# A decoder block on eight cores: x's first four tiles loaded singly, constants and high powers later, three tables one to three units later

**Profile.** One profiled execution on the slowest core, in us unless ns is written; L12 is line 12 of the kernel. 1 busy time (PEld: TensorE's weight loads), 2 busy tenths in 40 slices (PEclk: granted clock), 3 DMA queues, 4 the chain that ended last, 5 costly groups with the idle time before them and its releaser, 6 DMA issues.

```text
span 752.2 us, 6953 instructions; the slowest of 8 cores (747.8 to 752.2 us)
## 1 busy us (share of the span) xinstructions
PE 575.5 (77%) x2836; PEld 210.1 (28%) x2836; DVE 172.8 (23%) x432; ACT 71.0 (9%) x149; POOL 112.4 (15%) x140
## 2 busy tenths in 40 slices
PE   4997699999999979995866666666666666666665
PEld 2552244443544433322211111111111111111111
DVE  2780028991495381101000000000000000000001
ACT  1411011201112511102000000000000000000000
POOL 4829743501740000000000000000000000000000
PEclk9999799999999989999899999999999999999999
DMA  8999895799799899999999999999999999999995
GB/s 248 336 330 330 229 338 200 205 329 305 203 349 335 229 334 349 345 347 325 344 345 347 338 335 345 342 348 334 342 340 342 345 337 338 342 344 336 346 345 182
DMA packets 45614, 238.47 MB, mean 317 GB/s; under 512 B 13708, under 2 KB 14766, under 8 KB 17934
## 3 DMA queue, kind: packets, MB, share of 16 engines
q1 hardware_dynamic: 43360, 235.42, 93.4%
q0 software_dynamic: 560, 1.51, 0.7%
q10 hardware_dynamic: 1664, 1.11, 0.6%
HBM read 235.41 MB, written 0.52 MB: 314 GB/s over the span
## 4 chain that ended last, share of the span: by engine, by line
DMA 59%; PE 25%; DVE 7%; POOL 4%; SPq 2%; issue 1%; ACT 1%; DVEq 0%; POOLq 0%
DMA w_raw<-wstream 57%; PE main L952 12%; PE main L945 9%; DMA x<-x_t 2%; PE side L1062 2%; SPq L364 1%; PE side L1052 1%; DVE chain_tmp L326 1%; DVE chain_tmp L328 1%; DVE h L733 1%; SPq L372 1%; DVE chain_tmp L327 1%; DVE block_states L329 0%; DVE block_states L330 0%; PE side L1088 0%
## 5 line engine op out<-in xcount | busy, mean ns | idle before, releaser
L952 PE MATMUL main<-w_raw,h_own 128*64 128x512 f32 x832 | 201.2, 610 | 62.4 <-DMA w_raw<-wstream 62.4
L952 PE MATMUL main<-w_raw,relu_squared 128*64 128x512 f32 x512 | 125.0, 611 | 71.0 <-DMA w_raw<-wstream 71.0
L945 PE MATMUL main<-h,w_raw 128*128 128x512 f32 (+1 forms) x320 | 126.2, 550 | 12.0 <-DVE h L733 10.3
L952 PEld LDWEIGHTS main<-w_raw,h_own 128*64 128x64 f32 x832 | 53.4, 138 | 188.0 <-issue 108.3
L945 PEld LDWEIGHTS main<-h,w_raw 128*128 128x128 f32 x320 | 59.0, 193 | 76.9 <-issue 73.4
L952 PEld LDWEIGHTS main<-w_raw,relu_squared 128*64 128x64 f32 x512 | 32.3, 137 | 163.0 <-DMA w_raw<-wstream 111.5
L823 DVE TENSOR_TENSOR out_by_gain<-main,gain_wide 128x512 f32<-128x512 f32 x4 | 2.8, 692 | 235.3 <-ACT out_squares L548 235.3
L762 DVE TENSOR_SCALAR product_stage<-main,stats 128x512 f32<-128x512 f32 x8 | 6.0, 751 | 185.9 <-PE main L952 185.9
L952 PE MATMUL main<-w_raw,mixed 128*64 128x512 f32 x128 | 30.9, 627 | 5.9 <-DMA w_raw<-wstream 5.9
L538 ACT ACTIVATE relu_squared<-side 128x512 f32<-128x512 f32 x8 | 4.8, 597 | 193.8 <-PE side L974 193.8
L474 POOL TENSOR_TENSOR powers_by_b<-b_bar,powers 128x512 f32<-128x512 f32 x8 | 11.2, 1396 | 79.2 <-PE side L1052 79.1
(11 more groups left out here) (191 smaller groups left out, 381.7 us busy)
## 6 DMA issues: line engine op xcount, KB each, us to landing
w_raw<-wstream SPq DMA_DIRECT2D x216, 1024.0 KB, 32.5
x<-x_t SPq DMA_DIRECT2D x8, 512.0 KB, 17.2
w_raw<-wstream SPq DMA_DIRECT2D x4, 512.0 KB, 21.5
u_by_block<-u_stage SPq DMA_DIRECT2D x64, 32.0 KB, 3.3
c_padded<-c_pad ACTq DMA_DIRECT2D x4, 256.0 KB, 13.2
b_bar<-b_rows POOLq DMA_DIRECT2D x1, 512.0 KB, 11.7
x_own<-x_own POOLq DMA_DIRECT2D x1, 512.0 KB, 9.6
out_t<-out_by_gain SPq DMA_DIRECT2D x2, 256.0 KB, 2.1
```

Source lines behind the costliest of these rows:

```text
L945: ins = mm(banks[m], w[:, c], H[:, k, tokens], start=a and not (one_bank and m == 1), stop=z)
L952: ins = mm(bank[OWN * i:OWN * i + OWN], xk, w[:, BLK * i:BLK * i + BLK], start=first, stop=last)
```

**Timings so far.**

| | before |
|---|---|
| median of 3 runs, us | 758.0 (757.04 to 759.59) |
| profiled execution, us | 755.21 |
| its span on the slowest core, us | 752.2 |
| TensorE matmul busy, us | 575.5 |
| VectorE / ScalarE / GpSimd busy, us | 172.8 / 71.0 / 112.4 |
| moved by DMA | 238.47 MB, mean 317 GB/s |

**Task.**

```python
h = rms_norm(x, norm_mix_pre)
z = h @ w_in                      # q | k | v | u | gate_attn | gate_ssm, 2048 x 6400
q, k = partial_rope(q, pos), partial_rope(k, pos)
o_attn = sliding_window_gqa_sinks(q, k, v, sinks)      # window 128
o_ssm = s5_mixer(u, ...)          # 64 groups, 64 complex states each, over all earlier tokens
#   a = exp(lam * dt); s[t] = a * s[t-1] + b_bar @ u[t]; y = Re(C s) + D u; GELU; GLU
mixed = (sigmoid(g_attn) * (o_attn @ w_branch[:1024])
         + sigmoid(g_ssm) * (o_ssm @ w_branch[1024:])) @ w_out
x = x + rms_norm(mixed, norm_mix_post)
a = relu(rms_norm(x, norm_mlp_pre) @ w_up)
x = x + rms_norm((a * a) @ w_down, norm_mlp_post)      # everything in float32
```

**Patch.**

- x's first four tiles come one by one into a tile of their own (`x_first`), and VectorE scales each as it lands. The first weight unit's first half comes in a quarter (256 of 1024 columns) and the rest.
- The loads of b_bar and the unit matrix are issued after the fifth pair of squares, those of the fold, the mask and the rotary rows after the seventh, `c_padded` after ScalarE's last square.
- GpSimd forms powers 9 to 13 after the first table's product.
- Tables 0 to 3 are turned at units 11, 15, 18, 22 (9, 12, 17, 21 before); the first two block inputs with their chains, and the first output, one unit later.
- The two chunks of a pair of u are issued separately; for the last pair at different units.

```diff
@@ -126,15 +126,15 @@
 
 PAIRS = CT // 2
 PAIR_TILES = ST // PAIRS
-TABLE_AT = [9, 12, 17, 21, 33, 35, 38, 41]
-V_AT = [15, 23, 36, U_LAST + 6]
+TABLE_AT = [11, 15, 18, 22, 33, 35, 38, 41]
+V_AT = [16, 24, 36, U_LAST + 6]
 BU_AT = [n + 1 for n in V_AT]
 CHAIN_AT = [n + 1 for n in V_AT]
-Y_AT = [22, 30, 43, GLU_END - 3]
-UG_DONE = [U_END[0] + 3] + [U_END[p] + 2 for p in range(1, PAIRS)]
+Y_AT = [23, 30, 43, GLU_END - 3]
+UG_DONE = [U_END[0] + 3] * 2 + [U_END[c // 2] + 2 for c in range(2, CT - 2)] + [U_END[3] + 1, U_END[3] + 3]
 C_SIGN_AT = [8, 26, 34, 47]
 Y_READ_AT = U_LAST + 3
-ROPE_AT = 21
+ROPE_AT = 22
 VT_AT = 20
 S_AT = [42, 44]
 PT_AT = [46, 48]
@@ -167,6 +167,7 @@
 
     H = at("h", [KT, T], 96)
     XT = at("x", [KT, T], 96)
+    XFIRST = at("x_first", [4, T], 128)
     AP = at("relu_squared", [FT, OWN], 120)
 
     V = at("block_states", [PAIR_TILES, 2, NB], 128)
@@ -243,7 +244,9 @@
         attn_read = sem("attn_read")
         staged, turned = sem("staged"), sem("turned")
         turned_read = [sem("turned_read0"), sem("turned_read1")]
-        x_landed = [sem(f"x_landed{k}") for k in range(8)]
+        x_landed = [sem(f"x_landed{k}") for k in range(KT // 2)]
+        x_first_landed = [sem(f"x_first_landed{k}") for k in range(4)]
+        first_part_landed = sem("first_part_landed")
         gain_landed, cols_landed, consts_landed, par_landed, b_landed = (
             sem("gain_landed"), sem("cols_landed"), sem("consts_landed"), sem("par_landed"), sem("b_landed"))
         ones_set, h_ready, hp_ready, sq_ready, sq_read = (
@@ -264,6 +267,7 @@
         s_done, s_read, nmax_ready, exp_ready, probs_ready = (
             sem("s_done"), sem("s_read"), sem("nmax_ready"), sem("exp_ready"), sem("probs_ready"))
         pt_done, pt_ready, pv_done, op_ready = sem("pt_done"), sem("pt_ready"), sem("pv_done"), sem("op_ready")
+        ident_landed = sem("ident_landed")
         std_col_ready, col_ready = sem("std_col_ready"), sem("col_ready")
         ssm_gated = sem("ssm_gated")
         xo_landed, rows_landed, rows_wide, gain_wide = (
@@ -371,28 +375,34 @@
 
                 sp.dma_start(XT[:, 2 * k:2 * k + 2], xT[2 * k:2 * k + 2].rearrange("k p t -> p k t")).then_inc(x_landed[k], 16)
 
-            def u_by_block(p):
-
-                if p:
+            def u_by_block(p, c):
+
+                if p and c == 0:
                     sp.wait_ge(bu_done, p)
-                for c in range(2):
-                    sp.wait_ge(u_staged, 2 * p + c + 1)
-                    for g in range(8):
-                        sp.dma_start(UG[:, 8 * c + g], UST[SSM_C * g:SSM_C * (g + 1), c].rearrange("c (i k) -> c i k", i=L)
-                                     ).then_inc(ug_landed, 16)
-
-            window_tiles(0)
-            sp.dma_start(RAW[:, 0, 0], wstream[0, :, 0:HALF]).then_inc(first_half_landed, 16)
-            window_tiles(1)
+                sp.wait_ge(u_staged, 2 * p + c + 1)
+                for g in range(8):
+                    sp.dma_start(UG[:, 8 * c + g], UST[SSM_C * g:SSM_C * (g + 1), c].rearrange("c (i k) -> c i k", i=L)
+                                 ).then_inc(ug_landed, 16)
+
+            def first_tile(k):
+                sp.dma_start(XFIRST[:, k], xT[k]).then_inc(x_first_landed[k], 16)
+
+            first_tile(0)
+            sp.dma_start(RAW[:, 0, 0, 0:256], wstream[0, :, 0:256]).then_inc(first_part_landed, 16)
+            first_tile(1)
+            sp.dma_start(RAW[:, 0, 0, 256:], wstream[0, :, 256:HALF]).then_inc(first_half_landed, 16)
+            first_tile(2)
+            first_tile(3)
             sp.dma_start(RAW[:, 0, 1], wstream[0, :, HALF:]).then_inc(raw_landed[0], 16)
             for k in range(2, 8):
                 window_tiles(k)
                 if k % 2:
                     unit(k // 2)
-            pairs = list(range(PAIRS))
+            chunks = list(range(CT))
             for n in range(4, N_UNIT):
-                if pairs and SLOT_WAIT[n] >= 2 * UG_DONE[pairs[0]]:
-                    u_by_block(pairs.pop(0))
+                for k in range(2):
+                    if chunks and SLOT_WAIT[n] >= 2 * UG_DONE[chunks[0]]:
+                        u_by_block(chunks[0] // 2, chunks.pop(0) % 2)
                 unit(n)
             for i in range(2):
                 sp.wait_ge(y_out_ready, i + 1)
@@ -409,15 +419,18 @@
             tt = nc.gpsimd.tensor_tensor
             nc.gpsimd.memset(ONES[:], 1.0).then_inc(ones_set, 1)
             pool.dma_start(COLS[:], cols).then_inc(cols_landed, 16)
-            pool.dma_start(IDENT[:], consts[:, 0:P]).then_inc(consts_landed, 16)
-            pool.dma_start(FOLD[:], consts[:, P:2 * P]).then_inc(consts_landed, 16)
-            pool.dma_start(MASK[:], consts[:, 2 * P:2 * P + KEYS]).then_inc(mask_landed, 16)
-            pool.dma_start(BBAR[:], b_rows).then_inc(b_landed, 16)
-            pool.dma_start(ROPE[:], consts[:, 2 * P + KEYS:].rearrange("p (a t) -> p a t", a=2)).then_inc(rope_landed, 16)
 
 
             for k in range(KT // 2):
                 pool.wait_ge(sq_ready, k + 1)
+                if k == 4:
+                    pool.dma_start(BBAR[:], b_rows).then_inc(b_landed, 16)
+                    pool.dma_start(IDENT[:], consts[:, 0:P]).then_inc(ident_landed, 16)
+                if k == 6:
+                    pool.dma_start(FOLD[:], consts[:, P:2 * P]).then_inc(consts_landed, 16)
+                    pool.dma_start(MASK[:], consts[:, 2 * P:2 * P + KEYS]).then_inc(mask_landed, 16)
+                    pool.dma_start(ROPE[:], consts[:, 2 * P + KEYS:].rearrange("p (a t) -> p a t", a=2)
+                                   ).then_inc(rope_landed, 16)
                 first, second = SQX[:, 2 * (k % 2)], SQX[:, 2 * (k % 2) + 1]
                 if k == 0:
                     ins = tt(XSUM[:], first, second, ALU.add)
@@ -445,9 +458,9 @@
             pool.wait_ge(coef_ready, 1)
             for d, s, n, k in ((5, 6, 1, 6), (3, 5, 2, 5), (0, 4, 3, 3)):
                 powers(PW[:, :, d:d + n], PW[:, :, s:s + n], PW[:, :, k], n)
-            for d, k in ((8, 3), (9, 8), (10, 9), (11, 10), (12, 11), (13, 12)):
-                powers(PW[:, :, d:d + 1], PW[:, :, k:k + 1], PW[:, :, k], 1)
+            powers(PW[:, :, 8:9], PW[:, :, 3:4], PW[:, :, 3], 1)
             nc.gpsimd.memset(TMP[:, 0:1], 0.0).then_inc(powers_ready, 1)
+            pool.wait_ge(powers_ready, 1)
 
 
             pool.wait_ge(b_landed, 16)
@@ -478,6 +491,11 @@
                 link(tt(t, xr, pi, ALU.mult))
                 tt(AB[:, :, 1], AB[:, :, 1], t, ALU.add).then_inc(ab_ready, 1)
                 pool.wait_ge(ab_ready, c + 1)
+                if c == 0:
+                    for d in range(9, 14):
+                        powers(PW[:, :, d:d + 1], PW[:, :, d - 1:d], PW[:, :, d - 1], 1)
+                    nc.gpsimd.memset(TMP[:, 0:1], 0.0).then_inc(powers_ready, 1)
+                    pool.wait_ge(powers_ready, 2)
 
             pool.wait_ge(y_done, PAIRS)
             pool.dma_start(XO[:], x_own).then_inc(xo_landed, 16)
@@ -499,20 +517,22 @@
             act.dma_start(GAIN[:], gains.rearrange("p (a k) -> p a k", a=2)).then_inc(gain_landed, 16)
             for k in range(3):
                 act.dma_start(A[k][:], params[k]).then_inc(par_landed, 16)
-            act.dma_start(CP[:].rearrange("p (c q) r x -> p c (q r x)", q=4), c_pad[0:2].rearrange("c p m -> p c m")
-                          ).then_inc(c_landed, 16)
-            act.wait_ge(gain_landed, 16)
 
             def square(k):
                 if k >= 2:
                     act.wait_ge(sq_read, k - 1)
-                nc.scalar.activation(SQX[:, 2 * (k % 2):2 * (k % 2) + 2], XT[:, 2 * k:2 * k + 2], ACT.Square).then_inc(sq_ready, 1)
-
-            for k in range(KT):
-                if k % 2 == 0:
-                    act.wait_ge(x_landed[k // 2], 16)
-                if k % 2:
-                    square(k // 2)
+                x = XFIRST[:, 2 * k:2 * k + 2] if k < 2 else XT[:, 2 * k:2 * k + 2]
+                nc.scalar.activation(SQX[:, 2 * (k % 2):2 * (k % 2) + 2], x, ACT.Square).then_inc(sq_ready, 1)
+
+            for k in range(KT // 2):
+                if k < 2:
+                    act.wait_ge(x_first_landed[2 * k], 16)
+                    act.wait_ge(x_first_landed[2 * k + 1], 16)
+                else:
+                    act.wait_ge(x_landed[k], 16)
+                square(k)
+            act.dma_start(CP[:].rearrange("p (c q) r x -> p c (q r x)", q=4), c_pad[0:2].rearrange("c p m -> p c m")
+                          ).then_inc(c_landed, 16)
             act.wait_ge(angle_ready, 1)
             nc.scalar.activation(A[6][:], A[4][:], ACT.Sin)
             nc.scalar.activation(A[7][:], A[5][:], ACT.Sin).then_inc(trig_ready, 1)
@@ -728,9 +748,11 @@
                 tt(A[10][:], A[10][:], A[11][:], ALU.mult).then_inc(coef_ready, 1)
 
             def h_scaled(k):
-                if k % 2 == 0:
+                if k < 4:
+                    v.wait_ge(x_first_landed[k], 16)
```

(15 more changed lines are left out.)

**Predicted.** The weight stream was taken to set the end from 210 us, with TensorE emptying the ring too slowly before. Gains of 13.2 and 2 us less 3.5 us made 11.7 us: 746.5 us, range 742 to 752.5.

**After the run.** Change in run time: +0.83%.

The changed kernel took 764.62 us (median of 7 runs, 761.78 to 766.66), the kernel before beside it 758.0 us: ratio 1.0083, 95% interval 1.0060 to 1.0106. It is 0.8% slower; 1.5% faster was forecast. The median of 758.0 us is over 7 executions, two of which, at 783.0 and 788.1 us, were disturbed and are left out of the ratio like the most disturbed ones of the changed kernel; the other five took 756.5 to 759.6 us.

The account below looks back on a forecast made before the run.

Parts of the forecast that it names:

- The stream sets the end: From 210 us the weight stream bounds; TensorE's gains before that come off the end, up to about 20 us of idle.
- TensorE's wait of 11.3 us at the first table: At the first table TensorE waits for GpSimd's product; turning it two units later should remove this, part of 13.2 us.
- the low clock behind it: After the first table's wait, clock 0.66 slows eight transposes and the next half unit by about 1.9 us, expected to go.
- 3.5 us come back by VectorE: VectorE, nearly full behind the first table, becomes the limit at the first output: 3.5 us taken off the gain.
- The start gives 2 us: At the start, constants leave x's first tiles and the first matmul needs less data: an estimated 2 us gained.
- The sum, 11.7 us: Whole kernel: 13.2 us at the first table plus 2 us at the start less 3.5 us for VectorE.
- the 3% for slower: Whole kernel: chance 0.03 of being slower, beside 0.91 for faster and 0.06 for within 0.3%.
- the way it would be slower: VectorE's chain, slowed by GpSimd's tables, gives back all its gain and moved loads delay x: about 761 us.

**Why the prediction was wrong: the gain came, and a lower clock took more than all of it.**

The forecast was 746.5 us from 758 us: 13.2 us from the removed wait of TensorE for GpSimd at the first table, 2 us from the earlier start, less 3.5 us given back by waits for VectorE. Measured were 764.6 us.

**The main cause of the measured loss** is TensorE's granted clock. In every execution of the main comparison some pairs of cores end at 755 us or later with a low mean clock. In the profiled one cores 6 and 7 fall from 1.00 to 0.81 at 115 us and stay there to 275 us, which covers the stretch in which TensorE, and not the weight stream, sets the pace. A half of a unit of u (16 matmuls) takes 8.62 us instead of 7.07 us, the last matmul on u starts at 245.1 us instead of 236.9 us in the kernel before, and core 7 ends at 759.7 us. The cores of the same execution that do not fall there start that matmul at 224.4 to 227.3 us and end at 735.5 to 745.2 us. The slowest core is the time, so one pair is enough.

The Trainium skill's page "TensorE: Matmul & The Clock Gate" (Part 1, section "Seeing it yourself") states that a peak-current limiter can take a whole die to 13/16 of 2.4 GHz, 81.2%, as a third state beside the two. The trace agrees in the level, 0.81. It differs in the extent: cores 6 and 7 fell together at 115 us, and cores 4 and 5 of the same die were at 1.00 from 110 to 260 us and fell at 319 us. The measurement decides here: a pair, not the die. That a current limit is the reason was not measured in any run.

**Steps of the prediction, one by one.**

- *The stream sets the end, and what TensorE gains before about 210 us comes off it.* Right in the traced execution. On core 4 the last u matmul starts 12.5 us earlier and the core ends 12.3 us earlier. The same link carried the loss to the end.
- *TensorE's wait of 11.3 us at the first table and the low clock behind it go (13.2 us), 3.5 us come back by VectorE.* Right in mechanism and nearly in size. The wait is gone, and the new wait of TensorE for VectorE's states is 2.7 us (2.4 us the longest). The tables, powers and the issue of u alone took 9.1 and 10.3 us off on two chips, where the two terms make 9.7 us.
- *The start gives 2 us.* Right within the noise: the new loads alone gave 2.8 us (1.4 to 4.2 us by the interval). TensorE began at about 5 us instead of 10 us.
- *The sum, 11.7 us.* Where no pair of cores falls early it holds. The experiments ran on three other chips, called the second, third and fourth. On the third chip the same kernel took 753.6 us against 765.7 us, 12.0 us less (ratio 0.9841, 0.9805 to 0.9877); on the fourth the two executions without a late pair took 751.7 and 752.0 us, 14.9 us less than the kernel before; on the first chip the six cores that did not fall to 0.81 before 250 us gained 10.3 us.
- *The step that failed* is the one that was not written down: that TensorE, once busy without a pause, keeps the full clock that the kernel before had from 110 to 250 us. The prediction priced the clock only at the 1.9 us lost after the wait and put a later fall at nothing, without a reason. In its place the runs showed 160 us at 0.81: the last matmul on u 20.7 us later than on the core that kept its clock, and the core's end 24.2 us later. The kernel before already showed the danger. Its cores 0, 1, 4 and 5 ran at about 0.8 from 331 to 490 us, where the stream hid it. The upper end of the range, 752.5 us, and the 3% for slower rested on engines waiting for each other; the way it would be slower was named as VectorE's chain with late loads of x, and TensorE's waits for that chain were 2.7 us.

**What draws the fall.** Executions with a late pair, that is a pair of neighbouring cores 12 us or more later than the earliest pair, all kernels of a line on one chip:

| chip | kernel before | changed | changed, other start or pause | only the tables part | only the loads |
|---|---|---|---|---|---|
| second | 2 of 25 | not run | pause of 9.6 us at 79 us: 6 of 10; start at 21 us: 2 of 10 | 0 of 4 | 1 of 10 |
| third | 1 of 7 | 1 of 5 | start at 13 us: 0 of 4 | 2 of 4 | not run |
| fourth | 0 of 11 | 6 of 8 | start at 13 us: 1 of 6 | not run | not run |

Two things are shown. The chip has a part: the changed kernel, with no edit, had a late pair in 1 of 5 and in 6 of 8 executions on two chips, and late cores in 7 of 7 on the first, where the kernel before had 2 long executions of 7 (783.0 and 788.1 us, spans of the cores not on record). The kernel has a part as well: on the fourth chip it had 6 of 8 where the kernel before had 0 of 11. With TensorE's first matmul held from 5 us to 13 us, all else as changed, it had 1 of 6 there (a hint only, since chance alone gives such a split about once in ten times) and, where no pair was late, took 755.5 us, 1.5% less than before (ratio 0.9850). My first theory, that the missing pause at the first table is the whole cause, fell: with a pause of 9.6 us put back 6 of 10 executions had a late pair.

**The same fall at another time.** In every trace with a pair at 0.81 the low stretch is 159 to 161 us long: from 115 to 275 us and from 319 to 479 us in the changed kernel, from 320 to 481 us in the same kernel on another chip, from 331 to 490 us in the kernel before and in the one with the pause put back. The falls that start at 319 us or later make no core late. So a low mean clock alone does not mean a late core: on the fourth chip the kernel before had a pair with a mean clock below 0.96 in 3 of 11 executions and none was late, the changed kernel in 7 of 8, and six of these were late. On that chip the changed kernel thus had a falling pair more often, as far as the mean clock tells, and more of these pairs were late.

**What stays open.** The start held to 13 us points to TensorE's dense start at 5 us, and the start delayed to 21 us on the second chip (2 of 10) agrees; but the new loads alone, with the old tables, have the early start too, with 12.0 us of waiting at the table, and had 1 of 10, while the tables part alone, with TensorE's old start at 10 us, had 0 of 4 and 2 of 4. Which combination of early work and later density counts, and why an early fall comes at 115 us, is not settled, and the numbers of executions are small. The held start was not tried on the chip of the main comparison, so that it would cure the loss there is likely, not shown. And the clock of late pairs was seen directly only in the main comparison's trace. In most other executions it is inferred from a mean clock of 0.94 to 0.95, which is what the traced pairs with one fall of 160 us show (0.93 to 0.95), together with a span 15 to 27 us longer. A few late pairs, in the kernel before as well, are 28 to 42 us late, some with a mean clock near 0.81; they may be something else, and no trace shows one.

**What to carry to other kernels.**

When TensorE sets the pace of a long stretch, and above all when a change makes it busier there, price that stretch at the lower clock too: here 22% more time for 16 matmuls on u (8.62 against 7.07 us), which made a gain of about 12 us into a loss of 7 us. Read the granted clock of all cores by stretch and ask what the engine bounds there, since a mean of 0.95 stood on the fastest and on the slowest core of one execution. And compare on more than one chip, with the spans of all cores, before you call such a change faster or slower: holding the start by 8 us cost 0.4 to 0.5% where no pair was late, and late pairs came in 1 of 10 executions against 7 of 13 on the same two chips.

**What the runs showed of the hardware.**

- The granted clock has a third value, 0.81, held steadily: on core 7 every step of 5 us from 120 to 275 us reads 0.81, with TensorE 100% busy.
- It held for 159 to 161 us on each of the six pairs that fell in four traces (12 cores), whether it began at 115, 319 or 331 us. On core 7 it ended at 275 us though TensorE was busy without a pause from before 120 us to 285 us.
- It falls on pairs of neighbouring cores: 6 and 7 within a microsecond at 115 us, 4 and 5 of the same die together at 319 us.
- It depends on the chip and the execution: the changed kernel, the same program, had late cores in 7 of 7, 1 of 5 and 6 of 8 executions on three chips.
- It can hold for long and cost nothing: cores 4 and 5 ran at 0.81 from 319 to 479 us with a DMA share of 0.99 to 1.00, and ended first, at 735.5 and 737.8 us.
